# Decoder layer with an RG-LRU mixer and 64 experts: the requests for the down weights in the expert loop move from SyncE to ScalarE

## The diff under test

A load of the down weights becomes a function that takes the engine. The first two loads, ahead of the loop, stay with SyncE. Those of the loop are issued by ScalarE at the end of its step, after `ysb` and `y_rest`, on the same condition as before; ScalarE reads the expert's number itself. SyncE keeps the loads of gate and up.

```diff
     sp_pass, pool_pass, pe_pass = sem("sp_pass"), sem("pool_pass"), sem("pe_pass")
-    dve_pass = sem("dve_pass")
+    dve_pass, act_pass = sem("dve_pass"), sem("act_pass")
+
+    def load_wd(eng, i, j):
+        e = of_block(eng, i + j, 1, E - 1)
+        eng.dma_start(wd_raw[j % 2][:, :, :],
+                      w_down[bass.ds(e, 1)].rearrange("o p k c -> p (o k) c")
+                      ).then_inc(wd_loaded[j % 2], 16)
...
-            load_wd(0, 0)
+            load_wd(sp, 0, 0)
...
             sp.wait_ge(sh_up, 2 * FT)
-            load_wd(0, 1)
+            load_wd(sp, 0, 1)
...
                     load_wgu(i, j + 3, f)
-                if more >= 2:
-                    sp.wait_ge(down_done, DOWNS[1] + before(DOWNS, i, j + 1))
-                    sp.sem_inc(sp_pass, 1)
-                    load_wd(i, j + 2)
...
                     act.activation(y_rest[0:REST[b], c, :], bank[LO:LO + REST[b], 6 + c, :],
                                    ACT.Copy, scale=of_row[b][LO:LO + REST[b], 1, 1:2]
                                    ).then_inc(y_rest_ready, 1)
+                if more >= 2:
+
+                    act.wait_ge(down_done, DOWNS[1] + before(DOWNS, i, j + 1))
+                    act.sem_inc(act_pass, 1)
+                    load_wd(act, i, j + 2)
```

## The program it belongs to

```python
def _routed_experts(xt, idx, wts, w_gu, w_down):
    ...
    def body(b, acc):
        rows = lax.dynamic_slice(row_tok, (b * EXPERT_BLOCK,), (EXPERT_BLOCK,))
        rw = lax.dynamic_slice(row_w, (b * EXPERT_BLOCK,), (EXPERT_BLOCK,))
        e = block_e[b]
        gu = x_pad[rows] @ w_gu[e]                 # 1024 -> 2 * 256
        y = ((jax.nn.silu(gu[:, :f]) * gu[:, f:]) @ w_down[e]) * rw[:, None]
        return acc.at[rows].add(y)                 # 256 -> 1024
```

## Where the time went without the edit

| | before |
|---|---|
| time, median of 3 (lowest to highest) | 1330.15 us (1327.42 to 1332.71) |
| the profiled execution: its own time, its span | 1323.39 us, 1321.6 us |
| mean granted clock of TensorE | 0.975 |
| busy: PE, PEld, DVE, ACT, POOL | 93%, 83%, 62%, 33%, 50% |
| q1, the queue of SyncE's and ScalarE's direct requests: moved, share | 250.68 MB, 49.8% |
| q0, the indirect DMAs of GpSimd: moved, share | 68.82 MB, 21.1% |
| DMA share, 700 to 750 us, and rate | 1.02, 357 GB/s |

### One profiled run, no edit

How to read it: one execution, slowest core, us unless ns; L and a number is a source line. 1 busy time by engine, 2 the same in 40 slices (tenths; PEclk the granted TensorE clock), 3 DMA queues, 4 the chain that set the end, 5 groups by cost and what they waited for, 6 DMA issues and landing times. The chain is left out here.

```text
span 1321.6 us, 23551 instructions
## 1 busy us (share of the span) xinstructions
PE 1223.2 (93%) x7492; PEld 1102.0 (83%) x7492; DVE 825.8 (62%) x1685; ACT 431.8 (33%) x597; POOL 661.9 (50%) x556
## 2 busy tenths in 40 slices
PE   7999999669898989999999999999999999999974
PEld 7999999647686668998899997999999899999831
DVE  7474839376887616655666664666566566656538
ACT  5352542713333012332333232333223332333223
POOL 6222211220665555665676667656666766657310
PEclk9999999889999989999999999999999999999987
DMA  7111110323242389999999999999999999999754
GB/s 274 49 48 33 48 49 17 127 76 125 97 130 70 97 247 382 363 346 358 350 344 371 350 356 317 347 342 359 340 350 359 314 370 345 318 376 334 225 127 170
DMA packets 86406, 320.39 MB, mean 242 GB/s; under 512 B 18144, under 2 KB 34581, under 8 KB 61409
## 3 DMA queue, kind: packets, MB, share of 16 engines
q1 hardware_dynamic: 56991, 250.68, 49.8%
q0 software_dynamic: 29072, 68.82, 21.1%
q10 hardware_dynamic: 306, 0.40, 0.1%
HBM read 278.71 MB, written 53.16 MB: 251 GB/s over the span
## 5 line engine op out<-in xcount | busy, mean ns | idle before, releaser
L996 PEld LDWEIGHTS bank<-xT,wgu 128*128 128x128 f32 x4096 | 524.4, 192 | 22.8 <-issue 15.3
L996 PE MATMUL bank<-xT,wgu 128*128 128x164 f32 (+1 forms) x4096 | 531.1, 290 | 11.7 <-issue 5.6
L843 POOL DMA_INDIRECT xg<-h_rows,from_row x320 | 353.4, 1104 | 123.3 <-issue 96.7
L874 POOL DMA_INDIRECT routed_rows<-ysb,to_row x96 | 150.9, 1572 | 190.6 <-issue 184.4
L1145 ACT ACTIVATE ysb<-bank,of_row 128x512 f32<-128x512 f32 x64 | 44.0, 687 | 418.9 <-issue 219.2
L1414 DVE TENSOR_TENSOR wd_lo<-wd_raw,wd_hi 128x1024 fp32r<-128x1024 f32 x128 | 151.2, 1223 | 43.9 <-ACT wd_hi L1136 21.6
L121 PE MATMUL bank<-hT_hi,win_hi 128*128 128x348 f32 x384 | 124.2, 324 | 9.6 <-DVE hT_lo L556 9.6
L1136 ACT ACTIVATE wd_hi<-wd_raw 128x1024 fp32r<-128x1024 f32 x128 | 127.9, 1048 | 1.4 <-issue 0.6
L122 PE MATMUL bank<-hT_lo,win_hi 128*128 128x348 f32 x384 | 124.0, 323 | 0.0
L123 PE MATMUL bank<-hT_hi,win_lo 128*128 128x348 f32 x384 | 123.5, 322 | 0.0
L818 POOL DMA_INDIRECT expert_list<-entry,place x72 | 74.2, 1030 | 89.7 <-DVE place L1253 69.9
(11 more groups left out here) (221 smaller groups left out, 1774.5 us busy)
## 6 DMA issues: line engine op xcount, KB each, us to landing
wgu<-in_w_gu SPq DMA_DIRECT2D x128, 1024.0 KB
wd_raw<-in_w_down SPq DMA_DIRECT2D x64, 1024.0 KB
win_raw<-in_w_in SPq DMA_DIRECT2D x16, 512.0 KB, 3.9
xg<-h_rows,from_row POOLq DMA_INDIRECT x320
hT_raw<-in_hT SPq DMA_DIRECT2D x8, 520.0 KB, 7.8
wout_raw<-in_w_out SPq DMA_DIRECT2D x1, 4096.0 KB, 12.8
h_in<-in_h_rows SPq DMA_DIRECT2D x8, 512.0 KB
h_rows<-h SPq DMA_DIRECT2D x8, 512.0 KB
```

The source lines that it names most:

```text
L843: pool.indirect_dma_start(out=xg[b][:, g, :], out_offset=None, in_=h1_quarters, in_offset=bass.IndirectOffsetOnAxis(ap=from_row[b][:, g:g ...
L874: pool.indirect_dma_start(out=routed_rows, out_offset=bass.IndirectOffsetOnAxis(ap=to_row[b][0:r, half:half + 1], axis=0), in_=ysb[b][0:r, ...
L996: mm = pe.matmul(bank[:, 2 * f + half, 0:BLOCK[b]], wgu[b][:, f, k, c:c + P], xT[b][:, k, 0:BLOCK[b]], start=(k == 0), stop=(k == KT - 1))
```

## Timing with the edit

Run time went up by 1.1%.

The changed kernel took 1347.53 us (median of 4 runs, 1342.95 to 1363.23) where the kernel before took 1331.43 us (4 runs). The ratio is 1.0112 with a 95% interval of 1.0077 to 1.0146, so the change costs about 15 us (1331.43 x 0.0112 = 14.9).

What follows compares the result with a forecast made beforehand. It watched TensorE in the expert loop, with at most some 15 us to give. Losses of 7.7 and 3.9 us, less some 5 us, made 1330 + 7 = 1337 us, 8 times in 10 between 1319 and 1356 us.

Steps and rivals of the forecast that it cites:

- main term: TensorE's waits for low halves of down weights: 7.7 us plus 3.9 us lost, some 5 us back, +7 us in all.
- the engine to watch: TensorE in the expert loop, 505 to 1260 us: it stands still little, so at most some 15 us can be won.
- The price of a request: On ScalarE, between the rest rows and the next block's wd_hi: reading the number and issuing takes 1.1 us.
- The slack: Before the down product in the step shown: 1.2 us, of which the request takes nearly all.
- The term that failed: ScalarE's request delays wd_hi, wd_lo and the down product: 7.7 us plus 3.9 us, less some 5 us.
- the 7 steps that already waited: Steps where TensorE waited for low halves of the down weights, 9.2 us in all: each loses 1.1 us more, 7.7 us.
- as many others: As many further steps, with slack under 1.1 us, lose half as much: 3.9 us.
- took 5 us back: Some 5 us regained: while TensorE waits, gathers and weights catch up, and SyncE's requests come earlier.
- The term that was named and given no size: Second weight queue takes turns from gathers and stores: can cost more than it gives, up to a per cent.
- The way to not slower: ScalarE's slack hides the request in nearly all steps and the 5.6 us of waits without a releaser go: 1325 us.
- the 5.6 us without a releaser: TensorE waits in the expert loop with no releaser shown, 5.6 us: would go if gate and up weights travel freely.

## Looking back

### Why the prediction was right in direction, and wrong in its main term

The outcome: asking for the down weights on ScalarE's queue made the kernel 1.12% slower (1331.43 to 1347.53 us). The main cause is that a second queue carries weights, not ScalarE's time. All kernels that put 1 MB a step on ScalarE's queue were slower, by 0.8% or more: the down weights asked for behind `wd_hi`, where they delay nothing on its chain, gave 1.0117 (1.0071 to 1.0164), and half of gate and up asked for in ScalarE's idle time gave 1.0083 (1.0047 to 1.012). Kernels with all weights on SyncE's queue were not clearly slower: 1.002 (0.999 to 1.005) with the request's time alone on ScalarE, 0.9971 with the request tied to `ysb`, 1.003 with a small request whose number is read early, 1.0031 with twice the time (from seven of ten runs; three took 1363 to 1417 us).

- **What bounds the loop.** The prediction took TensorE as the engine to watch, since it waited for only 15 us. That it could not become much faster was right. But it said nothing of the DMA engines, whose share from 510 to 1250 us is 1.00 before the change: they are as full as TensorE. It also gave no price to TensorE's clock.
- **The price of a request.** It was put at 1.1 us on ScalarE, by the distance of two requests at the start of the loop. The wait of `wd_hi` came to 1.0 us in 48 steps. This size was right; that big blocks would hide the request under `y_rest` was not seen.
- **The slack.** This is the time from when the low half of the down weights is ready to when the up product ends and the down product can start. It was put at 1.2 us for the step shown, from an up product that ends at 832.27. That row was cut off where the view ended, at 39 matmuls. With a wider window it reads `826.68 7.12 PE L996 MATMUL bank<-xT,wgu 128*128 128x164 f32 x50 [0.96 <-issue]`, and the down product starts at 833.53. The low half was ready at about 831.1, so the slack was 2.4 us, twice what was reckoned and twice the price of a request. The small block shown after the change still has 2.1 us (811.31 - 809.2).
- **The term that failed.** The sum charged 7.7 us to the 7 steps that already waited and 3.9 us to as many others, and took 5 us back, +7 us in all. Two of the 7 waits, 5.7 of the 9.2 us, were the loop's entry and its last block, ahead of which no request stands. Inside the loop the wait grew by 6.2 us (3.6 to 9.8), much as reckoned, but it is not what made the kernel slower: with the request behind `wd_hi` that wait is gone inside the loop and the ratio is the same, 1.0117. The request's time alone gave a ratio of 1.002 (0.999 to 1.005), about 3 us (1332.44 x 0.002 = 2.7). With all weights on one queue the loop absorbs most of this delay or all of it.
- **The term that was named and given no size.** A second queue "takes turns from the gathers and stores" and could cost "up to a per cent": the second queue was the cause. It was put into the range, not into the sum. That the second queue costs is shown, that it costs by late gathers and stores is not. In one short stretch each the software queue had 54.2% of the DMA engines with one weight queue and 25.2% with two, but from 510 to 1250 us it had 34.8% before and after, and VectorE's waits for stores fell from 101.0 to 68.4 us, and to 21.8 us with the request behind `wd_hi`. Only in the slowest of the kernels tried is it different. That kernel, with the down weights on ScalarE's queue and the expert's number read early (ratio 1.0693), has late stores: VectorE waited 252.7 us for `ysb` to be free, in 50 steps, and TensorE 69.3 us for the low halves. The same order with one weight queue was at 1.003.
- **Where the time went.** In the profiled loop with the request behind `wd_hi`, 15 us longer than before, TensorE's waits account for 1 us and its own work at a granted clock of 0.98 in place of 1.00 for 12 us. Over the runs behind the ratio the mean granted clock was 0.963 there and 0.968 before. An estimate from these, with the mean times: 1347.6 us at 0.963 lose 50 us to the clock and 1332.9 us at 0.968 lose 43 us, so about 7 of the 15 us are clock. One trace is no mean: the profiled run with the request's time alone on ScalarE took 1344.99 us, where the median of that kernel is 1338.13 us, and its loop was 779 us long too. With half of gate and up on ScalarE's queue the clock was 0.972 against 0.973 before, and the kernel still took 0.8% more, so the clock is not all of it.
- **The way to not slower.** It said that gate and up weights would no longer stand behind down weights and that the 5.6 us without a releaser would go. They rose to 16.3 us. The Trainium skill, "DMA: Bandwidth & Descriptors", section "Issuing engines are not separate DMA queues", says that requests from several engines run on the same 16 DMA engines and save only the time of issuing; that no time was won agrees with it, and the runs add that time can be lost.

The measured 1347.5 us is 10 us above the forecast of 1337 us, in a range that went to 1356 us because of the term without a size. That the direction came out right is in part luck: the sum rests on a delay that alone cost no more than 0.5%, and the cause was left out of it.

What is shown is that 1 MB a step on a second weight queue costs. How is open. One thing goes with the cost: the time from 510 to 1250 us in which no packet of weights was under way, counted from the packet records of the traces. It was 20 us before and 26 to 36 us in the four other kernels with all weights on SyncE's queue, but 40 us with half of gate and up on ScalarE's queue, 50 us with the down weights asked for behind `wd_hi` and 65 us in the changed kernel. Weights on two queues travel side by side and leave longer stretches without any; whether this is the cause or follows from it no run tells. Why the early read is so dear beside a second queue is open: its trace shows stores late in nearly every step, but not what brings the loop into that order.

### What to carry to other kernels

Where the DMA engines are full (share 1.00 here), a second queue for large loads gave no time and cost 0.8% to 1.2%. Ask who else shares the engines, and try the loads on one queue first. One small request a step on an engine that idles some 6 us a step (ScalarE before `ysb`) cost 0.2% here, with an interval to 0.5%. When a slack is read from a timeline, take the window wider than the step: a row that is cut at the window's end looks like an early end. Compare an engine's busy time for the same work too, since a lower clock hides in it and not in the waits. And price a side effect that you name before you put it into the range only.

### What the runs showed of the hardware that was not expected

**TensorE stops inside an up product, and then its clock falls.** In the changed kernel, from 977.7 to 991.5 us, the up product of a small block took 13.7 us; without stops one takes 7.3 us. The timeline of TensorE:

```profile
977.72 2.06 PE L992 MATMUL bank<-xT,wgu 128*128 128x128 f32 x17
979.97 0.40 PE L992 MATMUL bank<-xT,wgu 128*128 128x128 f32 x2 [0.20 <-issue]
980.74 0.51 PE L992 MATMUL bank<-xT,wgu 128*128 128x128 f32 x3 [0.36 <-issue]
981.48 0.40 PE L992 MATMUL bank<-xT,wgu 128*128 128x128 f32 x2 [0.24 <-issue]
982.24 0.61 PE L992 MATMUL bank<-xT,wgu 128*128 128x128 f32 x4 [0.36 <-issue]
```

Two to four matmuls, then a stop, about every 0.75 us, and no wait that the profile shows. From 983 to 991 us the granted clock was 0.57. Another such place, in stretches (us, TensorE busy, weight load, VectorE, ScalarE, GpSimd, clock, DMA share, GB/s):

```profile
826.00:829.00 3.00, 3.00 (x21) 2.64 (x20) 0.00 (x0) 0.00 (x0) 2.41 (x2) 1.00 1.01 410
829.00:834.00 5.00, 3.58 (x21) 2.61 (x19) 1.48 (x7) 0.68 (x1) 3.79 (x4) 0.94 1.02 185
834.00:844.00 10.00, 8.04 (x35) 7.68 (x36) 5.59 (x8) 2.57 (x5) 5.45 (x5) 0.52 0.97 306
```

While TensorE stuttered (829 to 834 us, granted clock 0.94), the DMA engines stayed full but moved 185 GB/s, not 410. From 830 to 833 us nearly all of it was the software queue, and the same holds for 811 to 813 us of before, a place where TensorE stopped too; first after, then before:

```profile
q0 software_dynamic: 135, 0.47, 86.8%
q0 software_dynamic: 142, 0.40, 101.0%
```

After the stutter the granted clock was 0.52, close to the lower of its two levels, 1.2 GHz, for 10 us; before the change it was 0.59 from 818 to 822 us. Five such places hold most of the idle time without a releaser in this trace, 16.3 us. What stops TensorE there is open; no run took it apart.

**One order on ScalarE, two prices.** With the register's value read some microseconds earlier the kernel was 0.3% above before with one weight queue (1.003, 0.9997 to 1.0063) and 6.9% with two, where the later read on two queues gave 1.1%. A reading of this that was not tested: in a loop where stores, loads and products wait for each other a small shift can pick another steady order.
